# The order of logits, turned weights and value products on TensorE in a prompt's sparse attention

## The chip, the core and the metric

One core of a Trainium2 chip (trn2) runs the whole layer as one program. The metric is the device time of that one program, in microseconds (us), as the median of a few executions. Engines are named as in the profile: PE is TensorE (PEld its weight loads), ACT is ScalarE, DVE is VectorE, POOL is GpSimd, SP is SyncE. Each runs its own instructions in the order in which they are written and waits for the others through semaphores.

## What is computed

The program is one decoder layer for a prompt of 2048 tokens and a decoding batch: input projection, an RWKV mixer, a convolution mixer, sparse attention, an output projection and a gated feed-forward part. The change lies in the prompt's attention alone. Cut to what matters:

```python
# per block of 128 queries
score  = sum_h relu(qi_h . ki) * wi_h           # 4 indexer heads
sel    = the 256 keys with the highest score    # causal
logits = q . k * D**-0.5 + rel_bias             # 8 heads of 64, 2 key heads
p      = softmax(logits over sel)
o      = p @ v
```

## The kernel before

`attention_prompt` walks over 16 tiles of 128 queries. Tile `a` sees `keys(a)` = 128(a+1) keys. Work is cut into **slots** `(i, h)`, h = 0 to 7. In a slot of iteration i three tiles are in hand: tile a = i-2 has head h attended, tile i has its threshold searched (32 counting passes over the scores, in 8 shares, some on DVE, some on ACT, the last ones on ACT in iteration i+1), and tile n = i+1 is prepared (its q and k are normalised and turned in slot 2, its scores computed in chunks of 512 keys from slot 3 on). So the preparation ends with a = 12, the search on DVE with a = 13 and the search on ACT with a = 14; a = 15 has neither.

What TensorE does in a slot, in this order:

- **L**, the logits of the heads that come next: `ahead(a, h)` gives the next pair of heads (that of the next tile in slots 6 and 7). An even slot computes the key chunks 0 and 1 for both heads of the pair, an odd slot the chunks 2 and 3, which exist only from 1152 keys (tile 8) on. The two heads of a chunk go to different halves of the array's rows. They are written into a ring of four PSUM banks, which DVE empties (`reduce`, line 2768: adds mask and bias into `lg` and keeps the row's maximum `mxs`; line 2774 negates it).
- in slot 0 **O**, the turning of the last tile's outputs (line 2542), after DVE has divided them (line 2689).
- `act(scores)`: the last score chunk must have been read, since scores and turned weights share two PSUM banks.
- `attend`: keys come in groups of four tiles. **P** (line 2531) turns a group of weights through the identity, ACT copies it to `PT` (line 2635), **V** (line 2510) multiplies it by the values. `pv_order` gives P0 P1 V0 P2 V1 P3 V2 V3. P0 waits for **E**, the head's exponentials on ACT (line 2606). ACT writes the odd head's E right behind the first copy of an even slot, and the next even head's E at the end of an odd slot, behind its share of the search.
- in slot 2 **T**, the turning of the new q and k (lines 2567 to 2573); in slots 3 to 6 **S**, one score chunk (line 2510, operands kiT and qiT) in two halves, with ACT reading each half (line 2664).

All instructions on line 2510 are matmuls of the helper `mul`; they differ in their operands: kT,qT is L, V,PT is V, kiT,qiT is S.

The step counters of the semaphores are built from lists of names in the same order (`pe_n`), so an order is changed in two places.

Of the kernel before, what the change touches and what calls it, by code (L numbers as in the profile page):

```python
# [2228 lines left out]
def attention_prompt(nc, ident, t):  # L2229
# [5 lines left out]
    with ExitStack() as ctx:  # L2235
# [72 lines left out]
        def groups(a):  # L2308

            return [list(range(k, min(k + 4, a + 1))) for k in range(0, a + 1, 4)]  # L2310
# [18 lines left out]
        def ahead(a, h):  # L2329

            return (a, h // 2 + 1) if h // 2 + 1 < NH // 2 else (a + 1, 0)

        def half_chunks(a, half):

            return [(c, at, n) for c, (at, n) in enumerate(logit_chunks(a)) if c // 2 == half]
# [6 lines left out]

            return (len(logit_chunks(a)) - 1) // 2

        def logit_names(a, pair, half):

            return [f"L{a}_{pair}_{c}_{x}" for c, _, _ in half_chunks(a, half) for x in range(2)]

        def reduce_names(a, pair, half):

# [49 lines left out]
        for i, h, a, n in slots():  # L2400
            if a is not None:
                if a == 0 and h == 0:
                    pe_n += logit_names(0, 0, 0)
                    vec_n += reduce_names(0, 0, 0)
                    act_n += ["E0_0"]
                a2, pair = ahead(a, h)
                if a2 < QT:
                    pe_n += logit_names(a2, pair, h % 2)
                if h == 0 and a:
                    pe_n += [f"oT{a - 1}"]  # L2410
                pe_n += [f"{k}{a}_{h}_{g}" for k, g in pv_order(a)]
                act_n += ([f"o{a - 1}"] if h == 0 and a else [])
                for g, some in enumerate(copies_between(a, scalar_tests(i, h))[0]):
                    act_n += [f"e{a}_{h}_{g}"] + ([f"E{a}_{h + 1}"] if g == 0 and h % 2 == 0 else []) + scalar_test_names(some)
                vec_n += vector_test_names(i, vector_tests(i, h)[:1])
                if h == 0 and a:
                    vec_n += [f"rc{a - 1}", f"on{a - 1}"]
                if a2 < QT:
                    vec_n += reduce_names(a2, pair, h % 2)
            if n is not None:  # L2420
                if h == TURN:
                    pe_n += [f"Tq{n}", f"Tk{n}"]
                    vec_n += [f"{k}{n}" for k in ("r", "nq", "nk", "ni", "gq", "gi", "wi")]
                act_n += {0: [f"sq{n}"], 1: [f"std{n}"], TURN: [f"q{n}", f"k{n}"]}.get(h, [])
                if h == 1:
                    vec_n += [f"ss{n}"]
                c = scored(n, h, SCORE)
                if c is not None:
                    pe_n += [f"S{n}_{c}_{hp}" for hp in range(2)]
                    act_n += [f"R{n}_{c}_{x}" for x in range(4)]  # L2430
                c = scored(n, h, WEIGH)
                if c is not None:
                    vec_n += [f"A{n}_{c}_{x}" for x in range(4)]
                if h == NH - 1:
                    vec_n += [f"M{n}"]
            vec_n += vector_test_names(i, vector_tests(i, h)[1 if a is not None else 0:])
            act_n += scalar_test_names(copies_between(a, scalar_tests(i, h))[1] if a is not None else scalar_tests(i, h))
            if a is not None and h % 2 and ahead(a, h)[0] < QT:
                act_n += [f"E{ahead(a, h)[0]}_{2 * ahead(a, h)[1]}"]
            if 2 <= i - 1 < QT:  # L2440
                vec_n += {NH - 4: [f"{k}{i - 1}" for k in CLOSE], NH - 3: [f"{k}{i - 1}" for k in PICK]}.get(h, [])
            elif h == NH - 3 and 0 <= i - 1 < QT:
                vec_n += [f"mk{i - 1}"]
# [60 lines left out]
        @block.tensor  # L2504
        def _(pe):
            vec = lambda name: pe.wait_ge(*vec_s.at(name, 0))
            act = lambda name: pe.wait_ge(*act_s.at(name, 0))

            def mul(out, lhsT, rhs, start=True, stop=True):
                return pe.matmul(out, lhsT, rhs, start=start, stop=stop, skip_group_check=True)  # L2510

            def logits(a, pair, half):
                for c, at, n in half_chunks(a, half):
                    for x in range(2):
                        before = l_ring[f"L{a}_{pair}_{c}_{x}"][1]
                        if before:
                            vec(read(before))
                    for x in range(2):
                        name, r = f"L{a}_{pair}_{c}_{x}", slice(64 * x, 64 * x + 64)
                        mul(pb[l_ring[name][0]][:, 0:n], qT[r, a % 4, pair, :], kT[r, at:at + n]).then_inc(*pe_s.step(name))  # L2520

            def attend(a, h):
                for kind, g in pv_order(a):
                    name = f"{kind}{a}_{h}_{g}"
                    if kind == "P":
                        b, before = p_ring[name]
                        if before:
                            act("e" + before[1:])
                        act(f"E{a}_{h}")
                        for x, k in enumerate(groups(a)[g]):  # L2530
                            mm = pe.transpose(pb[4 + b][:, x * P:(x + 1) * P], lg[:, h, k * P:(k + 1) * P], ident)  # L2531
                    else:
                        b, _ = p_ring[f"P{a}_{h}_{g}"]
                        act(f"e{a}_{h}_{g}")
                        for x, k in enumerate(groups(a)[g]):
                            mm = mul(pb[6][:, HEADS[h] * D:(HEADS[h] + 1) * D], PT[:, b, x * P:(x + 1) * P], V[:, k, 64 * (h % 2):64 * (h % 2) + 64], k == 0, k == a)
                    mm.then_inc(*pe_s.step(name))

            def turn_outputs(a):
                vec(f"on{a}")  # L2540
                for b in range(4):
                    mm = pe.transpose(pb[7][:, b * P:(b + 1) * P], o_sb[:, 2 * b:2 * b + 2, :].rearrange("p h d -> p (h d)"), ident)
                mm.then_inc(*pe_s.step(f"oT{a}"))

            pe.wait_ge(v_ld, 16)
            scores = None
            for i, h, a, n in slots():
                if a is not None:
                    if a == 0 and h == 0:
                        logits(0, 0, 0)  # L2550

                    a2, pair = ahead(a, h)
                    if a2 < QT:
                        logits(a2, pair, h % 2)
                    if h == 0 and a:
                        turn_outputs(a - 1)
                    if scores:
                        act(scores)
                    attend(a, h)
                if n is not None and h == TURN:  # L2560
                    vec(f"gi{n}")
                    if a:
                        act(f"o{a - 1}")
                    if n:
                        act(f"k{n - 1}")
                    for b in range(4):
                        mm = pe.transpose(pb[7][:, b * P:(b + 1) * P], qkn[:, n % 2, b, :], ident)
                    mm.then_inc(*pe_s.step(f"Tq{n}"))
                    act(f"q{n}")
                    for b in range(2):  # L2570
                        pe.transpose(pb[7][:, b * P:(b + 1) * P], z[:, n % 2, 768 + b * P:768 + (b + 1) * P], ident)
                    pe.transpose(pb[7][:, 2 * P:3 * P], qkn[:, n % 2, 4, :], ident)
                    pe.transpose(pb[7][:, 3 * P:4 * P], kin[:, n % 2, :, :].rearrange("p a d -> p (a d)"), ident).then_inc(*pe_s.step(f"Tk{n}"))
                    act(f"k{n}")
                c = scored(n, h, SCORE)
                if c is not None:
                    at, m = chunks(keys(n))[c]
                    scores = f"R{n}_{c}_3"
                    for hp in range(2):

                        if c or hp:
                            act(f"R{n}_{c if hp else c - 1}_{1 if hp else 3}")
                        elif n:
                            act(f"R{n - 1}_{len(chunks(keys(n - 1))) - 1}_3")
                        for o in range(2):
                            mm = mul(pb[4 + o][:, 0:m], qiT[64 * o:64 * o + 64, hp, :], kiT[64 * o:64 * o + 64, at:at + m])
                        mm.then_inc(*pe_s.step(f"S{n}_{c}_{hp}"))
            turn_outputs(QT - 1)
# [925 lines left out]
```

## Time and profile before

| | |
|---|---|
| median of 3 runs | 5937.58 us (5937.07 to 5954.27) |
| the profiled execution | 5945.43 us, span 5943.8 us |
| mean granted TensorE clock | 0.848 of full speed |
| busy, share of the span | PE 82%, DVE 43%, ACT 32% |
| prompt attention in the span | 1735 to 3198 us |
| from its first attended tile on (a = 0 to 15) | 1770.0 to 3197.9 us |

A tile's stretch is taken from slot 0 of that tile to slot 0 of the next, at the store of the last tile's output. A row of the timeline gives start, duration, engine, line, operands and, in brackets, how long the engine sat idle before it and what released it. A granted clock of 0.50 is 1.2 GHz, one of 1.00 is 2.4 GHz. The fp32 matmuls L, V and S show two records each, the turnings P one: a group of four tiles is x4 in P and x8 in V, and L or S of one chunk for two heads is x4.

### The profile page before, as it was taken

To read this page: it belongs to the slowest core of one execution; us is meant where nothing else is said; L and a number is where in the kernel's file an instruction comes from. 1 tells how busy PE (TensorE), PEld (TensorE's weight loads), DVE (VectorE), ACT (ScalarE), POOL (GpSimd) and SP (SyncE) were. 2 spreads that over 40 slices of the span, in tenths; PEclk is the share of its full clock that TensorE was granted. 3 is DMA by queue.
4 is the path that set the end of the run, shared out by engine and by line. 5 is a ranking of instruction groups with operands and counts; after the bars stand their busy time and mean duration, and the time that the engine had idled before them with its cause. 6 is when DMAs were issued, how large, how long until landed. Compare 5 with 4: busy or idle time off the path is not lost. (4 is left out here: it accounts for less than half of the span.)

```text
span 5943.8 us, 68433 instructions
## 1 busy us (share of the span) xinstructions
PE 4890.8 (82%) x25340; PEld 3691.2 (62%) x25340; DVE 2526.8 (43%) x5235; ACT 1904.2 (32%) x3217; POOL 305.0 (5%) x473
## 2 busy tenths in 40 slices
PE   8999499998734566777776448888999999899999
PEld 4444388887612344545555135677888888787877
DVE  1111056765546776777861453323222222212133
ACT  1000033333326665666764432222111111101043
POOL 0000300000000000000001000010000000000000
PEclk9999589998855555666788768899999999999999
DMA  3110300000020000000002013443111111434321
GB/s 132 49 49 36 48 14 13 15 15 7 7 71 17 13 13 7 13 7 3 5 3 90 18 45 126 141 149 95 43 43 43 43 43 43 153 120 151 106 70 59
DMA packets 316997, 315.02 MB, mean 53 GB/s; under 512 B 145115, under 2 KB 266425, under 8 KB 310409
## 3 DMA queue, kind: packets, MB, share of 16 engines
q1 hardware_dynamic: 286713, 175.80, 11.0%
q0 software_dynamic: 30096, 136.76, 6.3%
q8 instruction: 112, 1.84, 0.1%
q14 instruction: 76, 0.62, 0.0%
HBM read 211.29 MB, written 102.33 MB: 53 GB/s over the span
## 5 line engine op out<-in xcount | busy, mean ns | idle before, releaser
L639 PE MATMUL fu_ps<-fu_h_hi,fu_w_lo 128*128 128x512 f32 (+1 forms) x1760 | 654.3, 372 | 34.9 <-DVE fu_h_lo L696 30.1
L640 PE MATMUL fu_ps<-fu_h_lo,fu_w_hi 128*128 128x512 f32 (+1 forms) x1760 | 653.5, 371 | 0.0
L641 PE MATMUL fu_ps<-fu_h_hi,fu_w_hi 128*128 128x512 f32 (+1 forms) x1760 | 652.2, 371 | 0.0
L2510 PE MATMUL ap_ps<-ap_V,ap_PT 128*128 128x64 f32 x2176 | 412.6, 355 | 216.7 <-ACT ap_PT L2635 216.1
L2510 PEld LDWEIGHTS ap_ps<-ap_V,ap_PT 128*128 128x128 f32 x2176 | 379.2, 263 | 270.7 <-ACT ap_PT L2635 270.6
L879 PE MATMUL fd_ps<-fd_w_lo,fd_a_hi 128*128 128x512 f32 (+1 forms) x1088 | 428.6, 394 | 21.5 <-DVE fd_w_lo L1010 18.1
L880 PE MATMUL fd_ps<-fd_w_hi,fd_a_lo 128*128 128x512 f32 (+1 forms) x1088 | 426.4, 392 | 0.0
L881 PE MATMUL fd_ps<-fd_w_hi,fd_a_hi 128*128 128x512 f32 (+1 forms) x1088 | 426.2, 392 | 0.0
L639 PEld LDWEIGHTS fu_ps<-fu_h_hi,fu_w_lo 128*128 128x128 f32 x1760 | 336.7, 191 | 93.8 <-issue 35.8
L640 PEld LDWEIGHTS fu_ps<-fu_h_lo,fu_w_hi 128*128 128x128 f32 x1760 | 336.6, 191 | 56.4
L641 PEld LDWEIGHTS fu_ps<-fu_h_hi,fu_w_hi 128*128 128x128 f32 x1760 | 336.2, 191 | 56.6
L271 PE MATMUL pi_psz<-pi_hT,pi_w 128*128 128x512 f32 (+1 forms) x880 | 341.0, 559 | 5.4 <-ACT pi_hT L236 5.4
L2531 PE MATMUL ap_ps<-ident,ap_lg 128*128 128x128 f32 x1088 | 223.9, 354 | 124.2 <-ACT ap_lg L2606 109.6
L2719 DVE TENSOR_SCALAR_CACHE_REDUCE ap_seen<-ap_sc,ap_srch 128x384 bf16<-128x384 f32 (+13 forms) x210 | 310.1, 1477 | 5.3
L2531 PEld LDWEIGHTS ap_ps<-ident,ap_lg 128*128 128x128 f32 x1088 | 174.0, 192 | 208.2 <-ACT ap_lg L2606 153.1
L2613 ACT ACTIVATE ap_sgn<-ap_sc,ap_srch 128x384 bf16<-128x384 f32 (+13 forms) x224 | 292.4, 1305 | 2.9
L672 ACT ACTIVATE fu_gpre<-fu_ps 128x512 f32<-128x512 f32 x88 | 52.5, 599 | 723.3 <-PE fu_ps L641 723.3
L271 PEld LDWEIGHTS pi_psz<-pi_hT,pi_w 128*128 128x128 f32 x880 | 171.5, 219 | 172.6 <-issue 171.7
L277 PE MATMUL pi_psz<-pi_w,pi_hT 128*128 128x512 f32 (+3 forms) x816 | 266.1, 489 | 0.0
L710 DVE TENSOR_SCALAR fu_gate<-fu_gpre,fu_cw 128x2048 f32<-128x2048 f32 x22 | 29.6, 1347 | 537.9 <-ACT fu_gprs L672 487.5
L1353 PE MATMUL rw_ps<-cv_up,cv_diag 128*128 (+1 forms) x1984 | 245.5, 276 | 0.0
L879 PEld LDWEIGHTS fd_ps<-fd_w_lo,fd_a_hi 128*128 128x128 f32 (+1 forms) x1088 | 202.5, 186 | 68.1 <-issue 18.1
(514 smaller groups left out, 8212.6 us busy)
## 6 DMA issues: line engine op xcount, KB each, us to landing
fd_x<-x SPq DMA_DIRECT2D x48, 512.0 KB, 4.6
aT<-fu_gate POOLq DMA_DIRECT2D x22, 1056.0 KB, 8.0
fu_w_raw<-in_ffn_up SPq DMA_DIRECT2D x44, 512.0 KB, 5.4
fd_a<-aT SPq DMA_DIRECT2D x32, 704.0 KB, 5.0
x<-fd_x POOLq DMA_DIRECT2D x32, 512.0 KB, 3.0
zT<-pi_zc POOLq DMA_DIRECT2D x44, 256.0 KB, 2.3
fd_w_raw<-in_ffn_down SPq DMA_DIRECT2D x10, 1024.0 KB, 11.7
za<-pi_za POOLq DMA_DIRECT2D x16, 546.0 KB, 3.2
```

The lines of the kernel that those rows point to most:

```text
L271: mm = pe.matmul(psz[:, bank, 0:n_tok], w[:, k, c * P:(c + 1) * P], hT[:, k, 0:n_tok], start=(k == 0), stop=(k == KD - 1))
L277: mm = pe.matmul(psz[0:n, bank, 0:m], hT[:, k, s * P:s * P + n], w[:, k, N_CM + at:N_CM + at + m], start=(k == 0), stop=(k == KD - 1))
L639: pe.matmul(out, wl, hh, start=(k == 0), stop=False)
L640: pe.matmul(out, wh, hl, start=False, stop=False)
L641: mm = pe.matmul(out, wh, hh, start=False, stop=(k == KD - 1))
L879: pe.matmul(out, a_hi[:, s, k, 0:n], w_lo[:, k, cols], start=first, stop=False)
L880: pe.matmul(out, a_lo[:, s, k, 0:n], w_hi[:, k, cols], start=False, stop=False)
L881: return pe.matmul(out, a_hi[:, s, k, 0:n], w_hi[:, k, cols], start=False, stop=last)
L2510: return pe.matmul(out, lhsT, rhs, start=start, stop=stop, skip_group_check=True)
L2531: mm = pe.transpose(pb[4 + b][:, x * P:(x + 1) * P], lg[:, h, k * P:(k + 1) * P], ident)
L2613: act.activation(sgn[:, 0:keys(g)], sc[:, g % 3, 0:keys(g)], ACT.Sign, bias=state[:, NCAND:NCAND + 1], accum_out=s2[:, 0:1]).then_inc(*act ...
L2719: dve.tensor_scalar(seen[:, 0:keys(i)], row, col(CAND), 0.0, ALU.is_ge, ALU.add, accum_out=got).then_inc(*vec_s.step(f"t{i}_{r}"))
```

## The change

The logits of the coming heads leave the front of the slot, except in slot 0. P0 and P1 are issued first, and one chunk (both heads) stands in front of each V, the rest in front of the last V. With four groups the order of an even slot turns from L(c0) L(c1) P0 P1 V0 P2 V1 P3 V2 V3 into P0 P1 L(c0) V0 P2 L(c1) V1 P3 V2 V3; with one group it turns from L P0 V0 into P0 L V0. Number, operands, PSUM banks and waits of the instructions are the same. ACT's and DVE's lists are not touched.

```diff
+        def logits_between(a, h):
+            a2, _ = ahead(a, h)
+            some = [chunk for chunk in half_chunks(a2, h % 2)] if a2 < QT else []
+            n = len(groups(a))
+            first = some if h == 0 else []
+            rest = [] if h == 0 else some
+            return first, [rest[g:g + 1] if g + 1 < n else rest[g:] for g in range(n)]
...
-            def logits(a, pair, half):
-                for c, at, n in half_chunks(a, half):
+            def logits(a, pair, some):
+                for c, at, n in some:
...
-            def attend(a, h):
+            def attend(a, h, between):
                 for kind, g in pv_order(a):
                     name = f"{kind}{a}_{h}_{g}"
+                    if kind == "V":
+                        logits(*ahead(a, h), between[g])
...
-                    a2, pair = ahead(a, h)
-                    if a2 < QT:
-                        logits(a2, pair, h % 2)
+                    first, between = logits_between(a, h)
+                    logits(*ahead(a, h), first)
                     if h == 0 and a:
                         turn_outputs(a - 1)
                     if scores:
                         act(scores)
-                    attend(a, h)
+                    attend(a, h, between)
```

## Rows read from the trace of the kernel before

**Rows 1.** The page's slices: TensorE's granted clock in tenths, 148.6 us each.

```profile
PEclk9999589998855555666788768899999999999999
```

In the next group the columns are the stretch, its length, busy time (and instructions) of PE, PEld, DVE, ACT and POOL, the granted clock, the share of the DMA engines and GB/s.

**Rows 2.** Busy time by stretch: tiles 0-3, 4-6, 7-11, 12, 13-14, 15.

```profile
1770.00:2015.50 245.50, 122.67 (x429) 74.30 (x427) 172.71 (x626) 145.45 (x379) 6.55 (x11) 0.52 0.05 14
2015.50:2279.10 263.60, 169.13 (x632) 116.08 (x631) 183.67 (x517) 160.24 (x348) 5.48 (x9) 0.54 0.04 11
2279.10:2822.20 543.10, 397.52 (x1636) 274.46 (x1636) 412.07 (x969) 345.75 (x630) 9.12 (x15) 0.62 0.03 8
2822.20:2941.80 119.60, 84.26 (x418) 57.35 (x419) 98.54 (x215) 81.12 (x138) 1.82 (x3) 0.74 0.01 4
2941.80:3131.40 189.60, 151.25 (x836) 110.65 (x834) 129.31 (x288) 132.36 (x205) 1.55 (x3) 0.78 0.01 4
3131.40:3197.90 66.50, 58.41 (x420) 48.85 (x420) 17.80 (x66) 31.92 (x47) 0.71 (x1) 0.95 0.02 5
```

**Rows 3.** Waits of the whole phase: us in total, times, longest.

```profile
PE ap_ps L2510 <- ACT ap_PT L2635: 216.1, 166, 5.5
ACT ap_PT L2635 <- PE ap_ps L2531: 161.1, 120, 8.6
PE ap_ps L2531 <- ACT ap_lg L2606: 109.6, 40, 5.8
PE ap_ps L2542 <- DVE ap_o L2689: 41.4, 14, 6.6
```

**Rows 4.** PE's timeline, tile 7: slot 4, start of slot 5.

```profile
2323.80 3.62 PE L2510 MATMUL ap_ps<-ap_kT,ap_qT 64*128 64x512 f32 x8
2330.11 1.32 PE L2531 MATMUL ap_ps<-ident,ap_lg 128*128 128x128 f32 x8 [2.68 <-ACT ap_lg L2606]
2331.43 3.68 PE L2510 MATMUL ap_ps<-ap_V,ap_PT 128*128 128x64 f32 x16
2335.03 2.08 PE L2510 MATMUL ap_ps<-ap_kiT,ap_qiT 64*128 64x512 f32 x4
...
2348.59 0.69 PE L2510 MATMUL ap_ps<-ap_V,ap_PT 128*128 128x64 f32 x2 [5.06 <-ACT ap_PT L2635]
```

**Rows 5.** ACT's timeline of the same slot 4.

```profile
2328.74 1.13 ACT L2606 ACTIVATE ap_lg<-ap_lg,ap_neg 128x1024 f32<-128x1024 f32 x1
...
2337.16 1.09 ACT L2664 ACTIVATE ap_rl<-ap_ps 128x512 f32<-128x512 f32 x2 [4.17 <-PE ap_ps L2510]
```

**Rows 6.** DVE's timeline, tile 7, slots 6 and 7.

```profile
2364.65 0.69 DVE L2768 CUSTOM_DVE_ANT_0 ap_lg<-ap_ps,ap_msk 128x512 f32<-128x512 f32 x1
...
2365.87 0.61 DVE L2768 CUSTOM_DVE_ANT_0 ap_lg<-ap_ps,ap_msk,ap_mxs 128x384 f32<-128x384 f32 x1
...
2378.68 0.69 DVE L2689 TENSOR_TENSOR ap_o<-ap_ps,ap_tot 128x512 f32<-128x512 f32 x1
```

**Rows 7.** PE's timeline: slot 6 of tile 7, then slot 4 of tile 3.

```profile
2362.99 1.94 PE L2531 MATMUL ap_ps<-ident,ap_lg 128*128 128x128 f32 x8 [3.93 <-ACT ap_lg L2606]
2364.76 3.67 PE L2510 MATMUL ap_ps<-ap_V,ap_PT 128*128 128x64 f32 x16
...
1985.76 1.97 PE L2510 MATMUL ap_ps<-ap_V,ap_PT 128*128 128x64 f32 x8 [0.69 <-ACT ap_PT L2635]
```

**Rows 8.** The granted clock in tile 11, slot 3: us, PE busy, PEclk.

```profile
2739.50:2743.70 4.20, 3.97 (x12) 0.50 0.00 0
2743.80:2747.10 3.30, 2.17 (x20) 1.00 0.02 5
```

**Rows 9.** PE's timeline of that stretch.

```profile
2739.49 2.08 PE L2510 MATMUL ap_ps<-ap_kT,ap_qT 64*128 64x512 f32 x4 [0.81 <-ACT ap_kiT L2654]
2741.50 1.97 PE L2531 MATMUL ap_ps<-ident,ap_lg 128*128 128x128 f32 x8
```

**Rows 10.** ACT in tile 13 (slot 1), PE in tile 15 (an even slot).

```profile
2955.66 1.08 ACT L2635 ACTIVATE ap_PT<-ap_ps 128x512 f32<-128x512 f32 x2 [2.41 <-PE ap_ps L2531]
...
3150.90 1.11 PE L2510 MATMUL ap_ps<-ap_V,ap_PT 128*128 128x64 f32 x8 [0.92 <-ACT ap_PT L2635]
```

More of the change, by code:

```diff
@@ L2343, in last_half, with logit_names @@
             return (len(logit_chunks(a)) - 1) // 2
-        def logit_names(a, pair, half):
-            return [f"L{a}_{pair}_{c}_{x}" for c, _, _ in half_chunks(a, half) for x in range(2)]
+        def logit_names(a, pair, c):
+            return [f"L{a}_{pair}_{c}_{x}" for x in range(2)]
+        def logits_between(a, h):
[5 more added lines that the diff above has]
+            return first, [rest[g:g + 1] if g + 1 < n else rest[g:] for g in range(n)]
         def reduce_names(a, pair, half):
@@ L2402, in attention_prompt @@
                 if a == 0 and h == 0:
-                    pe_n += logit_names(0, 0, 0)
+                    pe_n += [name for c, *_ in half_chunks(0, 0) for name in logit_names(0, 0, c)]
                     vec_n += reduce_names(0, 0, 0)
@@ L2406, in attention_prompt @@
                 a2, pair = ahead(a, h)
-                if a2 < QT:
-                    pe_n += logit_names(a2, pair, h % 2)
+                first, between = logits_between(a, h)
+                pe_n += [name for c, *_ in first for name in logit_names(a2, pair, c)]
                 if h == 0 and a:
                     pe_n += [f"oT{a - 1}"]
-                pe_n += [f"{k}{a}_{h}_{g}" for k, g in pv_order(a)]
+                for k, g in pv_order(a):
+                    if k == "V":
+                        pe_n += [name for c, *_ in between[g] for name in logit_names(a2, pair, c)]
+                    pe_n += [f"{k}{a}_{h}_{g}"]
                 act_n += ([f"o{a - 1}"] if h == 0 and a else [])
@@ L2549, in _ @@
                     if a == 0 and h == 0:
-                        logits(0, 0, 0)
-                    a2, pair = ahead(a, h)
-                    if a2 < QT:
-                        logits(a2, pair, h % 2)
+                        logits(0, 0, half_chunks(0, 0))
+                    first, between = logits_between(a, h)
+                    logits(*ahead(a, h), first)
                     if h == 0 and a:
```

## The prediction

> **What bounds the kernel now.** I read the page's clock line first: TensorE runs at about half speed just in the slices of the prompt's attention [rows 1]. The stretches by tile say that no engine is full there: of the 543.1 us of tiles 7 to 11 PE is busy for 397.5, DVE for 412.1, ACT for 345.8, and the clock is 0.62 [rows 2]. Only tile 15 is near to being PE's own (58.4 of 66.5 us, clock 0.95). The list of waits shows the rest as a relay between PE and ACT: V waits for ACT's copy in 166 places, 216.1 us in all, ACT waits for P in 120 places, 161.1 us, and P waits for the exponentials in 40 places, 109.6 us [rows 3]. The first of these is the wait that the change wants to fill. What counts is in which slots it lies, and what the logits hide where they stand now, so I went to the timelines.
>
> Slot 4 of tile 7 is the pattern of the even slots [rows 4, 5]. L of two chunks takes 3.62 us from 2323.80, ends near 2327.4, and PE then still waits for 2.68 us, until ACT's exponential of this head (2328.74 + 1.13) ends. P starts 0.24 us later at 2330.11. V follows with no wait in front of it, S follows V, and ACT has been idle for 4.17 us when it reads S at 2337.16. So in an even slot L lies in the shadow of ACT's search share and exponential, while P, V and S lie on the path: ACT's next share starts only when they are done. In the odd slot behind it V waits for 5.06 us, the largest piece of the 216.1, but what is late there is ACT's own search share, which stands in front of the copy. Moving L there buys nothing, and in tiles 0 to 7 an odd slot has no L at all.
>
> **Part 1: even slots 2 and 4.** E, not PE, sets the start of P in these slots (40 waits of P against 48 slots with h = 2, 4, 6 [rows 3]), so P starts when it did. Behind it stand now the same P, V and S plus L. One chunk of 512 keys for two heads costs about half of 3.62 to 3.79 us at 1.2 GHz, call the two 3.7 us, that is 0.46 us per 128 keys; what comes back is the wait of V for the first copy: 0.69 us in tile 3 and nothing in the slot of tile 7 [rows 4, 7]. I take 0.3 us from tile 4 on. Cost per slot at the low clock: 0.46(a+1) less 0.3 to 0.7, that is 0.1, 0.4, 0.8, 1.2 us in tiles 0 to 3, then 2.0, 2.5, 2.9, and 3.4 from tile 7 on (8 key tiles at most). Two slots each: 5 us for tiles 0 to 3, 15 for 4 to 6, 34 for 7 to 11. Nothing absorbs it: ACT waits for S (4.17 us before the row at 2337.16) and for T in slot 2.
>
> **Part 2: slot 6 and the end of a tile.** Here L belongs to the next tile's first pair, and DVE needs it for the work that ends with the output's division, for which PE waits 14 times, 41.4 us [rows 3]. In tile 7 DVE starts its reductions at 2364.65 and the second chunk's at 2365.87, and divides at 2378.68 [rows 6]; L lay ready long before. Now the first chunk comes after P: 2362.99 + 1.8 + 1.85 = 2366.6, 2.0 us late. The second comes after V0 (half of 3.67) and, with 384 keys, 1.4 us more: about 2369.9, 4.0 us late [rows 7]. PE's own delay there is hidden behind that. I take 4.3 us for each of tiles 7 to 11 (21 us), 2 for each of 4 to 6 (6 us), under 1 for each of 0 to 3 (3 us).
>
> **Part 3: tile 12.** It has the highest clock of the prepared tiles (0.74 [rows 2]), where L costs half; I take 6 us at the low clock, 3.5 with what follows.
>
> **Part 4: where it gains.** In tiles 13 and 14 there is no S and no T behind V. ACT is idle for 2.41 us in front of the first copy because L stands in front of P [rows 10]: that comes back, in about six slots of tile 13 (DVE, 83% busy there, allows some 6 us of it) and four of tile 14 (6 us with the tile's end). In tile 15 an even slot's V1 waits 0.92 us for a copy that stands behind an exponential [rows 10]; three such slots and 0.25 us elsewhere make 3 us. Together 15 us.
>
> Odd slots of tiles 8 to 12 stand at nothing: behind S, P must now wait some 1.2 us for ACT's reading of the scores, which L covered, but V behind it waits for ACT anyway (5.06 us in the row of tile 7). If that cover were gone, it is 1.2 less the saved L, under 1 us per slot, 10 in all.
>
> At the low clock throughout: 5 + 15 + 34 + 30 + 6 - 15 = **+75 us**.
>
> **Part 5: the clock.** In tile 11 one chunk of L (2.08 us) and the P behind it (1.97 us), with nothing else in the stretch of 4.20 us, were followed by a granted clock of 1.00 instead of 0.50, that is 2.4 GHz instead of 1.2 [rows 8, 9]. The new order puts P0 P1 and one chunk of L next to each other in every even slot. If the clock rises behind them, V (3.68), the second chunk (1.85) and S (2.08) run at twice the speed and give back up to 1.8 + 0.9 + 1.0 = 3.7 us [rows 4], all of a slot's 3.4. I count on it from tile 4 on, where P takes 1.3 us and more, and there only half the time: what I see in front of P today is L at a rising clock that is lost again in the wait for E. So: 1.8 us per slot for 2 and 4 in tiles 7 to 11 instead of 3.4, 3.3 per tile's end instead of 4.3, 15 instead of 21 us for tiles 4 to 6, 3.5 for tile 12. Sum: 8 + 15 + 18 + 16.5 + 3.5 - 15 = **+46 us**.
>
> The Trainium skill ("TensorE: Matmul & The Clock Gate", Part 4: PE-mode transpose) states that turnings through the identity do not count as activity for the clock. By that rule P next to L would raise nothing, and the sum would stay at +75 us. The row of tile 11 speaks against it, since L alone filled but half of the stretch ahead of the rise.
>
> **The base.** The profiled execution took 5945.43 us (span 5943.8), the median is 5937.58; +46 on the profiled one is 5991, on the median 5983. I shade it to 5980, for odd slots of tiles 8 to 12 whose V may run at the higher clock.
>
> **The rivals.** (a) The clock pays nothing back: +75, 5945.4 + 75 = 6020 in the profiled execution, 6012 as median. For it: 0.52 to 0.54 in tiles 0 to 6 although L of up to 3.6 us stands in every even slot. (b) The clock pays nearly all: slots 2 and 4 at 0.3 to 0.6 us, ends at 2.6: 7 + 10 + 16 + 2 - 15 = +20, less some 10 in the odd slots of tiles 8 to 12, where L beside P would let 3.7 us of V run in 1.9: about +8, so 5946. It decides if the clock is 0.8 or more in tiles 7 to 11. (c) Faster: the waits of V do come back, in even slots too. That needs E ready when PE arrives, as in tile 13; then each slot gains its 0.3 us to 2.4 us. With the 15 us of tiles 13 to 15 and 1 us in each of the 20 odd slots of tiles 8 to 12, and even slots at zero, it is -35: 5903. It decides if P's wait for E is under L's 3.7 us less V's wait; in tile 7 P waits 2.68 us on top of L, so P could have started no earlier than 2330.11. (d) DVE becomes the bound in tiles 7 to 12: chunks that come 4 to 5 us late also hold up the masks, for which I see slack today (DVE busy 412 of 543 us [rows 2]). One such delay per tile more, 5 us x 6: +76 to +105, up to 6040.
>
> **How the numbers follow.** My forecast (5962 to 5998) 0.50; (a) 0.20; (b) 0.14; (c) 0.08; (d) 0.08. Leaving out (c) and half of (d) and the far part of (b) the range is 5942 to 6025. A change of 0.3% (18 us) is about what a measurement of this kernel can tell from none. Below 5920: 0.07. Within 5920 to 5955: (b), and a little of (c), 0.16. Above: 0.77.
>
> **What would show it.** In slot 4 of tile 7: P still released by ACT's exponential, L in front of V with no wait between, ACT's wait for S up from 4.17 by 1.5 to 3.7 us. P's wait for the exponentials up from 109.6 by L's time, to 200 us or more; V's wait for the copy down by less than a third, the rest being that of odd slots. Tiles 13 to 15 shorter, all others longer; tiles 7 to 11 by 30 to 55 us. The prediction is wrong if P in even slots starts earlier than E before, if the clock in tiles 7 to 11 passes 0.8, or if DVE's wait at a tile's end does not grow.

## The result and the profile after

The changed kernel takes 6030.26 us (median of 4 runs, 6026.04 to 6045.11) against 5945.9 us for the kernel before (4 runs, 5937.07 to 5954.27): a ratio of 1.0147, 95% interval 1.0119 to 1.0174, some **84 us slower**. The forecast was 5980 us, range 5942 to 6025. The sign is right and the size is not: against a growth of 42 to 46 us, the measured one is about twice as large. Ratios leave out slow executions, of which there was one: of the 12 of the kernel with both cures and slots 6 and 7 in front, one took 6330.34 us, at a clock of 0.756.

The profiled executions have spans of 5943.8 and 6043.5 us, 99.7 us apart; the one after is the slowest of its four. Line numbers are 13 higher now: L2522 is L, V and S; L2545 is P, L2556 O, L2580 T, L2648 the copy to `PT`, L2619 E, L2677 the reading of scores, L2781 `reduce`, L2824 the last product of the normalising of the new k.

The page's clock line of the kernel after, for [rows 1]:

```profile
PEclk9999599998755556556678858898999999999999
```

Busy time by stretch, for [rows 2] (columns as there):

```profile
1770.00:2033.90 263.90, 125.21 (x424) 75.08 (x421) 173.15 (x626) 144.99 (x378) 6.55 (x11) 0.51 0.04 13
2033.90:2327.40 293.50, 159.97 (x630) 104.58 (x630) 185.23 (x519) 159.94 (x348) 5.48 (x10) 0.58 0.03 10
2327.40:2923.10 595.70, 393.17 (x1638) 257.86 (x1637) 413.61 (x969) 346.88 (x630) 9.14 (x16) 0.61 0.02 7
2923.10:3045.40 122.30, 88.90 (x422) 57.91 (x421) 98.52 (x213) 81.27 (x138) 1.82 (x4) 0.71 0.01 4
3045.40:3230.20 184.80, 153.47 (x836) 111.96 (x834) 129.75 (x288) 132.65 (x205) 1.51 (x2) 0.76 0.01 4
3230.20:3293.60 63.40, 56.11 (x420) 45.20 (x420) 18.29 (x66) 31.91 (x47) 0.77 (x2) 1.00 0.02 5
```

Against [rows 2] the stretches grew by 18.4 us (tiles 0 to 3), 29.9 (4 to 6), 52.6 (7 to 11) and 2.7 (12), and shrank by 4.8 (13 and 14) and 3.1 (15): 95.7 of the 99.7 us. The engines have the same number of instructions to run. In tiles 7 to 11 the clock is 0.61 against 0.62. That mean is a balance: by slots it rose in slots 2 and 4 and fell in slots 3, 5 and 7.

Waits of the whole phase after, for [rows 3]:

```profile
DVE ap_lg L2781 <- PE ap_ps L2522: 408.7, 97, 17.6
PE ap_ps L2545 <- ACT ap_lg L2619: 223.6, 48, 7.9
ACT ap_PT L2648 <- PE ap_ps L2545: 190.4, 125, 7.3
PE ap_ps L2522 <- ACT ap_PT L2648: 164.0, 87, 5.5
PE ap_ps L2556 <- DVE ap_o L2702: 40.3, 14, 6.4
PE ap_ps L2580 <- DVE ap_kin L2824: 30.3, 13, 3.2
```

V's wait for the copy fell by 52 us (216.1 to 164.0), which is what the change does. P's wait for the exponentials rose by 114 (109.6 to 223.6): L no longer fills it. Two rows tell of DVE. It waited for logits 43 times and 254.0 us before, 97 times and 408.7 us now. And the last row is new in size: T waits for DVE in 13 places, 30.3 us (one place and 2.8 us before). The prediction has no such wait.

Slot 2 of tile 7 shows it. PE's timeline of the kernel after:

```profile
2348.10 1.94 PE L2545 MATMUL ap_ps<-ident,ap_lg 128*128 128x128 f32 x8 [7.31 <-ACT ap_lg L2619]
2349.97 2.08 PE L2522 MATMUL ap_ps<-ap_kT,ap_qT 64*128 64x512 f32 x4
2351.98 1.24 PE L2522 MATMUL ap_ps<-ap_V,ap_PT 128*128 128x64 f32 x8
2353.15 1.13 PE L2522 MATMUL ap_ps<-ap_kT,ap_qT 64*128 64x512 f32 x4
2354.21 1.10 PE L2522 MATMUL ap_ps<-ap_V,ap_PT 128*128 128x64 f32 x8
2358.56 0.66 PE L2580 MATMUL ap_ps<-ident,ap_qkn 128*128 128x128 f32 x4 [3.24 <-DVE ap_kin L2824]
```

DVE's timeline of the same slot, and the row of ACT that waits behind T:

```profile
2352.19 0.69 DVE L2781 CUSTOM_DVE_ANT_0 ap_lg<-ap_ps,ap_msk 128x512 f32<-128x512 f32 x1 [7.76 <-PE ap_ps L2522]
...
2354.31 0.48 DVE L2781 CUSTOM_DVE_ANT_0 ap_lg<-ap_ps,ap_msk,ap_mxs 128x256 f32<-128x256 f32 x1 [0.81 <-PE ap_ps L2522]
...
2356.12 0.22 DVE L2807 RECIPROCAL ap_ss<-ap_ss 128x11 f32<-128x11 f32 x1
...
2358.28 0.22 DVE L2824 TENSOR_TENSOR ap_kin<-ap_kin,ap_gain 128x64 f32<-128x64 f32 x1
...
2359.25 0.60 ACT L2663 ACTIVATE ap_qT<-ap_ps 128x512 f32<-128x512 f32 x1 [7.81 <-PE ap_ps L2580]
```

The same slot in the kernel before, PE and DVE:

```profile
2299.44 1.94 PE L2531 MATMUL ap_ps<-ident,ap_lg 128*128 128x128 f32 x8 [3.60 <-ACT ap_lg L2606]
2301.22 3.67 PE L2510 MATMUL ap_ps<-ap_V,ap_PT 128*128 128x64 f32 x16
2304.68 1.06 PE L2567 MATMUL ap_ps<-ident,ap_qkn 128*128 128x128 f32 x4
...
2301.72 0.22 DVE L2811 TENSOR_TENSOR ap_kin<-ap_kin,ap_gain 128x64 f32<-128x64 f32 x1
```

Before, DVE had the new q and k ready at 2301.94, while T came at 2304.68, 5.24 us behind the start of P: 2.7 us to spare. In DVE's list `reduce` stands in front of the normalising. Now DVE sits idle for 7.76 us until the first chunk is there (2352.19), reduces both chunks, normalises, and is done at 2358.50. T comes 10.46 us behind the start of P. Here the clock did rise behind P and L (the second V takes 1.10 us and not 1.97), and PE was through with its whole list near 2355.3; all of it went into 3.24 us of waiting for DVE.

Slot 4 of tile 7, PE's timeline after, for [rows 4], and ACT's row for [rows 5]:

```profile
2383.58 1.94 PE L2545 MATMUL ap_ps<-ident,ap_lg 128*128 128x128 f32 x8 [6.09 <-ACT ap_lg L2619]
2385.45 2.08 PE L2522 MATMUL ap_ps<-ap_kT,ap_qT 64*128 64x512 f32 x4
2387.46 1.97 PE L2522 MATMUL ap_ps<-ap_V,ap_PT 128*128 128x64 f32 x8
2389.36 2.08 PE L2522 MATMUL ap_ps<-ap_kT,ap_qT 64*128 64x512 f32 x4
2391.36 1.97 PE L2522 MATMUL ap_ps<-ap_V,ap_PT 128*128 128x64 f32 x8
2393.26 2.08 PE L2522 MATMUL ap_ps<-ap_kiT,ap_qiT 64*128 64x512 f32 x4
...
2395.39 1.08 ACT L2677 ACTIVATE ap_rl<-ap_ps 128x512 f32<-128x512 f32 x2 [8.47 <-PE ap_ps L2522]
```

P is still released by E, L stands in front of V with no wait, and ACT's wait for S is 8.47 instead of 4.17 us, 4.3 more; 1.5 to 3.7 was forecast. Every row here is at the low clock, though P and a chunk of L stand side by side. It is not so in all tiles. Slot 4 of tile 10 in the same execution begins with the same order:

```profile
2737.33 1.94 PE L2545 MATMUL ap_ps<-ident,ap_lg 128*128 128x128 f32 x8 [4.61 <-ACT ap_lg L2619]
2739.20 2.08 PE L2522 MATMUL ap_ps<-ap_kT,ap_qT 64*128 64x512 f32 x4
2741.20 1.19 PE L2522 MATMUL ap_ps<-ap_V,ap_PT 128*128 128x64 f32 x8
...
2745.43 1.13 PE L2522 MATMUL ap_ps<-ap_kiT,ap_qiT 64*128 64x512 f32 x4
```

Here the clock rose behind L, and V (1.19 instead of 1.97 us) and S (1.13 instead of 2.08) ran at the high level. Slot 4 had a granted clock of 0.50 in tiles 7, 8 and 9 and was 4.3, 4.5 and 3.7 us longer than before; in tiles 10 and 11 it had 0.91 and 0.90 and was 1.8 and 2.3 us shorter.

### The profile page after: what moved, and what is told of

The parts are those of the page before. It is cut to its first block and busy times, and to the rows that moved or that the text cites. A ratio compares the mean times of both kernels' runs of the same rounds, so it can differ in the third digit from the quotient of the medians.

```text
span 6043.5 us, 68438 instructions
## 1 busy us (share of the span) xinstructions
PE 4887.8 (81%) x25340; PEld 3663.1 (61%) x25340; DVE 2531.4 (42%) x5235; ACT 1905.9 (32%) x3217; POOL 305.1 (5%) x473
## 5 line engine op out<-in xcount | busy, mean ns | idle before, releaser
L2522 PEld LDWEIGHTS ap_ps<-ap_V,ap_PT 128*128 128x128 f32 x2176 | 361.0, 252 | 318.1 <-ACT ap_PT L2648 260.6
L2522 PE MATMUL ap_ps<-ap_V,ap_PT 128*128 128x64 f32 x2176 | 396.4, 343 | 164.3 <-ACT ap_PT L2648 164.0
L2545 PE MATMUL ap_ps<-ident,ap_lg 128*128 128x128 f32 x1088 | 235.0, 368 | 251.8 <-ACT ap_lg L2619 223.6
L2545 PEld LDWEIGHTS ap_ps<-ident,ap_lg 128*128 128x128 f32 x1088 | 185.5, 201 | 306.3 <-ACT ap_lg L2619 257.4
```

## The experiments

A slot's length is taken here from its first copy on ACT (to `PT`) to the same copy of the next slot; the last slot of tile 15 ends at the start of its own last copy. The table gives, for the profiled execution of each kernel, the change of these lengths against the kernel before, summed over the 16 tiles, and beside it the change of the median in the timed runs.

| kernel | slot 0 | 1 | 2 | 3 | 4 | 5 | 6 | 7 | sum | timed |
|---|---|---|---|---|---|---|---|---|---|---|
| the change | -8.1 | 1.0 | 36.0 | -2.7 | 13.3 | 7.9 | 21.9 | 26.9 | 96.3 | +84 |
| slot 2 alone | 0.1 | -1.2 | 44.8 | 2.8 | 3.5 | 1.4 | 3.3 | -1.9 | 52.8 | +54 |
| slot 4 alone | 0.4 | 0.3 | -0.8 | -2.5 | 9.9 | 3.6 | 14.4 | -6.1 | 19.3 | +22 |
| slot 6 alone | 0.5 | -0.4 | -1.3 | 3.4 | 0.1 | -2.1 | 24.2 | 15.4 | 39.8 | +39 |
| odd slots alone | -5.7 | 5.4 | -9.1 | -1.6 | -6.9 | 5.7 | -8.9 | 27.5 | 6.4 | +5 |
| q, k normalised first | -8.1 | 0.9 | 5.1 | -1.9 | 1.2 | 7.7 | 16.3 | 31.5 | 52.7 | +71 |
| chunks together | -5.5 | 4.3 | 24.8 | 0.4 | -4.2 | 5.2 | 7.2 | 22.1 | 54.4 | +47 |
| both of these | -5.5 | 5.3 | -5.8 | 2.1 | -6.2 | 5.1 | 5.5 | 22.4 | 23.0 | +15 |
| both, slots 1 to 5 alone | -8.1 | 3.1 | -3.9 | 0.8 | -9.3 | 7.7 | 4.4 | -2.0 | -7.3 | -8 |

**Where it is lost: one kind of slot at a time.** Four kernels move the logits in slot 2, in slot 4, in slot 6 or in the odd slots, and leave them in front elsewhere. For slot 2 (the others have `h == 4`, `h == 6`, `h % 2`):

```diff
-            first = some if h == 0 else []
-            rest = [] if h == 0 else some
+            first = [] if h == 2 else some
+            rest = some if h == 2 else []
```

> The logits are moved in slot 2 of every tile alone; everywhere else they stand in front as before. In the changed kernel slot 2 is 45 us longer over tiles 0 to 11, and 9 us shorter over tiles 12 to 15. Theory A (DVE's queue): in slot 2 DVE reduces the logits before it normalises the q and k of the tile to come, and T waits for these; so the slot pays L and then DVE's chain. The move alone costs the same here: +36 us (30 to 42) against the kernel before, and PE's wait for DVE in front of T stands in 11 or more tiles. Rival B (PE's time alone, as the prediction had it): L less V's wait, 27 us in tiles 0 to 11 less 9, +18 us, and no wait of PE for DVE in front of T. Rival C (the slots don't add up, since each slot's lateness shows only when the others are late too): under +10 us.

Measured: 5985.15 us against 5931.09, ratio 1.0082 (1.0065 to 1.0099), +54. Slot 2 grew by 44.8 us, and T waits for DVE in this row of the phase's waits:

```profile
PE ap_ps L2580 <- DVE ap_kin L2824: 28.0, 12, 3.2
```

So 28 of the 44.8 us stand in front of T. Moving the logits in the one slot costs more than half of the whole change, and more than theory A (30 to 42) and either rival expected; the rest of the +54 lies behind it, 7.1 us of it in tile 15.

> The logits are moved in slot 4 alone. In the changed kernel slot 4 is 21 us longer over tiles 0 to 9 and 8 us shorter over tiles 10 to 15. Here no preparation of q and k stands behind the reduction on DVE. Theory A: PE's time alone, where E is late; +13 us (8 to 20). Rival B (every even slot costs what slot 2 costs): +36 us. Rival C (the clock falls more, since less stands next to S): tiles 10 and 11 no longer gain, +20 us or more.

Measured: 5953.1 us, 1.0032 (1.0021 to 1.0044), +22. That is a little above theory A's 8 to 20 and inside rival C's 20 or more; slot 4 itself grew by 9.9 us. As rival C has it tile 10 no longer gained there (+3.6 us), while tile 11 still did (-2.2). Which tiles gain is another set than in the change: slot 4 had a clock of 0.79, 0.92 and 0.91 in tiles 7, 9 and 11, and 0.50 and 0.58 in tiles 8 and 10, with the same order in it. Slot 6 grew by 14.4, of which 10.6 lie in tiles 12 and 13; what links the two slots there I have not followed.

> The logits of the next tile's first pair are moved in slot 6 alone; slot 7 keeps its own in front. In the changed kernel slots 6 and 7 together are 49 us longer. Theory A (DVE's chain to the tile's end starts late): most of it belongs to the late chunks of slot 6, +35 us (28 to 45), with PE's wait for the outputs as long as in the changed kernel. Rival B (half of it belongs to slot 7, whose chunks then stand behind P too): +25 us or less here, and the rest shows with the odd slots.

Measured: 5970.22 us, 1.0062 (1.0045 to 1.0079), +39, with slots 6 and 7 together at 39.6. The tile's end costs what lateness of the next tile's first logits would: the prediction's Part 2 has 30 us.

> The logits are moved in the odd slots alone, which have some from tile 7 on. Theory A: nothing in tiles 7 to 12 apart from slot 7 at the tile's end (where DVE waits for them), and a gain in tiles 13 and 14, where ACT no longer waits for L before its first copy: 0 us (-8 to +8). Rival B (slot 7's chunks cost half of what slots 6 and 7 show together): +15 to +25 us. Rival C (V's wait in odd slots is really filled): -20 us or more.

Measured: 5935.83 us, 1.0010 (1.0001 to 1.0020), +5. The odd slots are nearly free, but not because nothing happens: slots 0, 2, 4 and 6 get shorter by 30.6 us, and slot 7 gives 27.5 back, all of it in tiles 10 to 14 (3.5, 6.5, 3.5, 9.5 and 8.4 us). Either DVE sets the end there, so that time won earlier in a tile is lost at it, or the next tile's chunks 2 and 3, which slot 7 computes, come too late. The last pair of runs decides between the two.

The four cost 54 + 22 + 39 + 5 = 120 us one by one, and 84 together. Chunks that are both late at one tile's end would delay it once; slots 6 and 7 cost 39.6 and 18.7 us in the two runs and 48.8 together. How the rest of the difference arises is not shown.

**What T waits for.** The changed kernel with one step moved in DVE's list: in slot 2 the normalising of q and k stands in front of `reduce`. PE's and ACT's lists are untouched.

```diff
+                    if n is not None and h == TURN:
+                        prepare(n)
...
-                if n is not None and h == TURN:
-                    zi, qn = z[:, n % 2, :], qkn[:, n % 2, :, :]
...
```

`prepare` holds the steps that are taken out below, from the reciprocal to `wi`; the names in `vec_n` are moved with it.

> The changed kernel with one thing more: in slot 2 DVE normalises the q and k of the tile to come before it reduces the logits, not behind. TensorE's order is that of the changed kernel. Theory A (DVE's queue is what made slot 2 dearer than L): the wait of T for DVE (41 us, 15 times) goes, slot 2 is 15 to 20 us longer than before the change instead of 45 over tiles 0 to 11, and the kernel takes 59 us more than before the change (50 to 68) instead of 84. Rival B (PE's time alone made slot 2 long, the wait for DVE is its shadow): nothing moves, +84 us.

Measured: 6003.6 us (5982.95 to 6008.79), 1.0120 (1.0106 to 1.0135) over the kernel before, +71. That lies between theory A's 50 to 68 and rival B's 84. The profiled execution was the fastest of the four. In it slot 2 went from +36.0 to +5.1 us, and of T's wait for DVE one wait of 1.4 us is left in the phase instead of 13 with 30.3 us. (The expectations count this wait from 1735 us on, with the preparation that runs ahead of tile 0.) So the mechanism of theory A is there. Its worth in the median is smaller, 13 us: the three other executions are 20 us and more above the profiled one, at a mean clock of 0.844 to 0.845 instead of 0.852.

That profile shows one thing more. Slot 4, where nothing was changed, went from +13.3 to +1.2 us. In tile 7 PE's rows are those of the changed kernel, with the same 6.09 us of idle time in front, and yet the clock rose:

```profile
2354.86 1.94 PE L2548 MATMUL ap_ps<-ident,ap_lg 128*128 128x128 f32 x8 [6.09 <-ACT ap_lg L2622]
2356.72 1.85 PE L2525 MATMUL ap_ps<-ap_kT,ap_qT 64*128 64x512 f32 x4
2358.50 1.11 PE L2525 MATMUL ap_ps<-ap_V,ap_PT 128*128 128x64 f32 x8
...
2361.63 1.13 PE L2525 MATMUL ap_ps<-ap_kiT,ap_qiT 64*128 64x512 f32 x4
```

In this execution slot 4 had 0.69 to 0.93 in each of tiles 7 to 11. So the new order does get the higher clock in slot 4, in some tiles and executions and not in others, and part of what slot 2 won here is that clock too.

> The kernel before, with DVE's normalising of q and k in slot 2 put before the reduction of the logits. Theory A: before the change the reduction had its logits in time in most tiles, so T waited for DVE for 13 us in three tiles only; 3 to 10 us less. Rival B: the reduction now comes later by 3 us in each tile, and the exponential behind it too: 5 us more or worse.

The same step in the kernel before: 5934.56 us, 1.0001 (0.9992 to 1.0009), neither the gain of theory A nor the loss of rival B. Where the logits are early, the order on DVE is worth nothing. So what the previous kernel wins is the repair of a new wait, and no gain of its own.

**What the clock does.** The changed kernel with all chunks of a slot (two in an even one) in front of V0, behind P0 and P1:

```diff
-            return first, [rest[g:g + 1] if g + 1 < n else rest[g:] for g in range(n)]
+            return first, [rest if g == 0 else [] for g in range(n)]
```

> The changed kernel, but both chunks stand in front of V0, none in front of V1. PE's work and its place behind P are the same; the second chunk reaches DVE earlier by V0 and a later P. Theory A (DVE's lateness sets slot 2 and the tile's end): slots 2, 6 and 7 get shorter by up to 1.8 us each where there is a second chunk (tiles 4 to 12), in all 15 us less than the changed kernel, +70 us (60 to 78). Theory A' (the prediction's clock): P and 3.7 us of logits without a gap raise the granted clock in tiles 7 to 11 from 0.61 to 0.7 or more, and slot 4 gets shorter too: +50 us or less. Rival B (PE's time alone): the same as the changed kernel, +84 us.

Measured: 5979.51 us (5976.92 to 5981.33), 1.0075 (1.0061 to 1.0090), +47, so 37 us better than the change. Tiles 7 to 11 and slot 4 of tile 7 on PE:

```profile
2314.40:2879.60 565.20, 364.24 (x1638) 248.53 (x1637) 412.92 (x969) 347.03 (x630) 9.11 (x15) 0.64 0.03 8
```

```profile
2372.37 3.56 PE L2522 MATMUL ap_ps<-ap_kT,ap_qT 64*128 64x512 f32 x8
2375.86 2.00 PE L2522 MATMUL ap_ps<-ap_V,ap_PT 128*128 128x64 f32 x16
2377.79 1.13 PE L2522 MATMUL ap_ps<-ap_kiT,ap_qiT 64*128 64x512 f32 x4
```

With two chunks in one piece the granted clock rises during the second one, and V takes 2.00 instead of 3.94 us, S 1.13 instead of 2.08. Slot 4 turns from +13.3 to -4.2 us, at 0.70 to 0.91 in each of tiles 7 to 11. PE is busy for 364 us in tiles 7 to 11 instead of 393, with the same number of instructions. The changed order has the same effect in some slots; here it comes in every one, and all four executions lie within 5 us, at a mean clock of 0.851 to 0.854 against 0.843 to 0.847. Theory A' had the time (+50 or less), but its 0.7 or more in tiles 7 to 11 was not reached (0.64). The 37 us are not the clock's alone: the second chunk also reaches DVE sooner, and 19.5 us of the profiles' difference lie in slots 6 and 7, where DVE's lateness sets the length. How the two causes divide there is not shown. In slot 4 the 17.5 us go with V and S at the high level. Slot 2 still costs 24.8 us, and T still waits for DVE, 24.3 us in the phase: the clock does nothing for DVE's queue.

> Two cures in one kernel: both chunks of logits stand together between P1 and V0 (as in e7, +47 us), and in slot 2 the vector engine normalises the next tile's q and k before it reduces the logits (as in e6). Theory A (most of what slot 2 still costs in e7, 24.8 us, is the turning T waiting for the vector engine's late normalising): the wait of T falls from 34.9 us to 15 or less, slot 2 costs 0 to 10 us in all, and the kernel stands at +20 to +35 us over the kernel before; what is left is the tiles' ends (slots 6 and 7, about 29 us). Theory B (in e7 the rest of slot 2 is TensorE's own time for logits that now stand behind E): the wait of T falls but slot 2 keeps 18 us or more, and the kernel stands at +40 to +50.

Both at once: 5954.05 us (5948.96 to 5958.5, 10 runs), 1.0025 (1.0015 to 1.0035), +15. Of T's wait for DVE 1.4 us are left, slot 2 is at -5.8 us, and the kernel is 5 us below the range of its theory A. Slot 2 of tile 7:

```profile
2318.51 1.94 PE L2548 MATMUL ap_ps<-ident,ap_lg 128*128 128x128 f32 x8 [7.31 <-ACT ap_lg L2622]
2320.38 3.79 PE L2525 MATMUL ap_ps<-ap_kT,ap_qT 64*128 64x512 f32 x8
2324.10 2.22 PE L2525 MATMUL ap_ps<-ap_V,ap_PT 128*128 128x64 f32 x16
2326.15 0.61 PE L2583 MATMUL ap_ps<-ident,ap_qkn 128*128 128x128 f32 x4
```

T follows V without a wait, 7.64 us behind the start of P instead of 10.46. With the chunks together, normalising first is worth 32 us (from +47 to +15), about the 31 us that slot 2 gets shorter in the profiles. The clock in tiles 7 to 11 is 0.67. The two cures take back 69 of the 84 us, and nearly all that is left of the slots' cost is the tiles' ends, 27.9 us in slots 6 and 7.

**Away from P.** The same two chunks together, but in front of the slot's last V (`if g == n - 1`), with no cure on DVE:

> Both chunks of logits stand together, but in front of the last V of the slot (P0 P1 V0 L L V1 with two groups) and so no longer next to the turnings P. Theory A (e7 was cheaper than the changed kernel since P and two chunks of L side by side raise the granted clock; the row of V between them keeps it low): the clock in tiles 7 to 11 is 0.62 or less, slot 4 costs 10 us or more in all again, and the kernel stands at +80 to +110 us over the kernel before. Theory B (e7 was cheaper only since the vector engine got the second chunk earlier): here the second chunk comes no later than in the changed kernel and the first one V0 later, so +80 to +95 with slot 4 as in the changed kernel (13.3 us), the clock having no part. Theory C (it is enough that the two chunks stand together, next to P or not): +45 to +60, clock 0.64 in tiles 7 to 11.

Measured: 6172.33 us, 1.0392 (1.0366 to 1.0417), +234. All three expectations missed the size. They reckoned with two groups of keys; from tile 8 on there are three and four, and the last V is the very end of the slot. Tiles 8 to 15 hold 170 of the 242 us, slot 1 among them, where no T stands. Waits of ACT in its phase:

```profile
ACT ap_lg L2619 <- DVE ap_neg L2787: 80.8, 18, 8.2
ACT ap_rl L2677 <- DVE ap_sc L2834: 63.8, 11, 7.2
ACT ap_ss L2660 <- DVE ap_ss L2803: 21.2, 6, 4.4
```

166 us of waiting of ACT for DVE, over whatever stands behind `reduce` there: the row maximum that E needs, the weighing of the scores, the sum of squares. So T was only the first to notice. The clock of tiles 7 to 11 is 0.57, as theory A has it, but with DVE late everywhere this run doesn't tell whether L must stand next to P or only in one piece. That is left open.

**The gains of the last tiles.** The kernel before with the new order in slots 1 to 5 of tiles 12 to 15 alone:

> The logits are moved in slots 1 to 5 of tiles 12 to 15 alone. Theory A: there ACT is idle before the first copy because L stands in front of P, and neither T nor the end of a tile stands behind: 10 us less than the kernel before (5 to 15). Rival B (the clock or DVE takes it back, as in tile 15 of the run with slot 2 alone): 0 us.

Measured: 5938.3 us (12 runs), 1.0009 (1.0001 to 1.0018): no gain. In its profile tiles 13 and 14 are 7.3 us shorter, tile 12 is 3.4 and tile 15 is 6.5 us longer (69.3 against 62.8 us). The rows of tiles 13 and 14 and of tile 15:

```profile
2937.50:3119.40 181.90, 141.15 (x835) 102.20 (x834) 129.28 (x286) 132.09 (x205) 1.52 (x2) 0.84 0.01 4
3119.40:3188.60 69.20, 63.91 (x405) 52.23 (x403) 17.91 (x67) 31.27 (x46) 0.75 (x1) 0.84 0.02 5
```

Tile 15 ran at 0.84 where [rows 2] have 0.95. After the change, with the same order in this tile, it ran at 1.00. PE is busy for 63.9 of 69.2 us here, so the clock decides the length, and a small gain ahead of it can be lost in it.

**A version without the losses.** Both cures, and the logits of slots 6 and 7 back in front; then also those of the odd slots (`front = h not in (2, 4)`):

```diff
-            first = some if h == 0 else []
-            rest = [] if h == 0 else some
+            front = h in (0, 6, 7)
+            first = some if front else []
+            rest = [] if front else some
```

> The kernel with both cures (e10, +15 us timed, +23 in its profiled run, of which slots 6 and 7 hold 27.9), and the logits of slots 6 and 7 back in front: so slots 1 to 5 alone are changed, with q and k normalised first and both chunks together. Theory A (what e10 still costs is the lateness of the next tile's first logits at each tile's end): slots 6 and 7 fall from +28 to between 0 and +10 us, slots 0 to 5 stay at about -5, and the kernel stands at -12 to +5 us against the kernel before, which the measurement tells apart from e10 (+15). Theory B (slot 7's growth in tiles 10 to 14 is the vector engine being full, whatever stands in slot 6; e4 showed it with the odd slots alone): slots 6 and 7 keep 15 us or more and the kernel stands at +8 to +18.

> As e12, and the odd slots' logits back in front too: slots 2 and 4 alone are changed, with both chunks together and q and k normalised first. Theory A (with TensorE's extra time given back by the clock and the vector engine's queue mended, logits behind P in an even slot cost nothing, and they gain where P comes earlier in tiles 12 to 14): slots 2 and 4 together at -12 to 0 us and the kernel at -10 to +5. Theory B (logits behind E still lengthen the even slots): +8 to +20. If A holds here and in e12, none of the changed order's slots gives anything that the end of the program sees.

Measured: 5934.98 us for the first against 5942.84 (23 runs), 0.9982 (0.9974 to 0.9991), 8 us faster and the fastest kernel of this study; 5943.85 us for the second, 1.0003 (0.9994 to 1.0012). In the first, slots 6 and 7 fell from 27.9 to 2.4 us, so those ends were logits that came late for the next tile, and not a full DVE (theory A). For the 27.5 us that slot 7 gave back in the run of the odd slots this is the likely reading too. The clock in tiles 7 to 11 is 0.65:

```profile
2285.20:2823.50 538.30, 368.52 (x1638) 256.74 (x1637) 412.11 (x969) 346.85 (x630) 9.14 (x15) 0.65 0.03 8
```

In both, slots 2 and 4 cost nothing over the 16 tiles: -13.2 and +0.9 us. The two kernels differ in the odd slots alone; the 9 us between them lie mostly in tiles 13 and 15, and tile 15's length also moves with the clock, as the run before shows. The most that any version of the change gave is this 0.2%, under the 0.3% that the prediction called the least to be told from none.

## Why the prediction came out as it did

**Right.** The relay was read rightly: E releases P in the even slots, so L behind P lengthens the slot (48 waits of P for E, 223.6 us, forecast 200 or more), V's wait fell by less than a third (24%), and all tiles to 12 got longer. Tiles 14 and 15 got shorter; tile 13 stayed as it was. The sign follows from this step.

**The terms side by side.** Change in us, by slots of the profiled executions. The prediction gives one figure for tiles 4 to 6 with the clock counted; its 6 us of clock are taken off slots 2 and 4 here.

| | forecast (+46) | the same at the low clock (+75) | measured |
|---|---|---|---|
| slot 2, tiles 0 to 11 | 16 | 27 | 43.9 |
| slot 4, tiles 0 to 11 | 16 | 27 | 18.1 |
| slots 6 and 7, tiles 0 to 11 | 25.5 | 30 | 36.4 |
| the other slots, tiles 0 to 11 | 0 | 0 | 3.5 |
| tile 12 | 3.5 | 6 | 2.4 |
| tiles 13 to 15 | -15 | -15 | -7.9 |
| sum | 46 | 75 | 96.4 |

**Wrong: Part 1, slot 2.** This is the step that failed. It says "Nothing absorbs it: ACT waits for S [...] and for T in slot 2", and prices both slots at PE's time for L. It never asks what stands behind `reduce` in DVE's list in slot 2, and so puts T's wait for DVE at nothing. The slot cost 43.9 us where the forecast has 16, and T's wait grew by 27.5 us, from 2.8 to 30.3. Already in tiles 1 to 3, priced at 0.4 to 1.2 us, slot 2 grew by 3.3 to 3.9. That the wait is DVE's order and not PE's time is shown from both sides: with the normalising first all of it but 1.4 us goes, and most of the slot's cost with it (13.6 us are left in tiles 0 to 11 of that favourable execution, near the 16 priced for L itself), while the same step in the kernel before does nothing. Rival (d) had DVE in it, and its +76 to +105 holds the measured growth, but it put the harm on the masks of tiles 7 to 12.

**Mis-sized: the tiles' ends, the last tiles, the odd slots.** The ends (Part 2) cost 36.4 us against 25.5. In tiles 7 to 11 they took 21.0, which is Part 2's price at the low clock (21) and not the 16.5 with Part 5's share off; in tiles 4 to 6 it was 11.4 instead of 6. The share that Part 5 took off there did not come. Part 4's gains were 8 us instead of 15: tile 13 won 9.8 us in slots 0 to 6 and lost 9.8 in slot 7, to the next tile's late logits. Part 4 has only one sentence on the tile's end, for tile 14; with slots 6 and 7 in front tile 13 is 5.8 us shorter. The odd slots of tiles 8 to 11, put at nothing, cost about 3.

**Part 5, the clock.** It took 29 us off, counting on the higher clock in half of the cases. In slot 4 that came out: 18.1 us measured, 16 forecast, 27 at the low clock throughout, with the clock up in tiles 6, 10 and 11 (0.70, 0.91 and 0.90) and at 0.50 in tiles 4, 5, 7, 8 and 9. One row [rows 8, 9] was thin ground for it, and the half was a guess; another execution could have given more or less, as the 0.69 to 0.93 of the kernel with the normalising first shows. In slot 2 the clock rose too (the second V took 1.10 us), but the time went into T's wait for DVE. At the tiles' ends it gave nothing. So rival (a), the clock paying nothing back, is nearer in time (+75) for the wrong reason: its slot 4 is 9 us too dear, and it too lacks T's wait for DVE. The mean clock of tiles 7 to 11, by which rivals (a) and (b) were to be told apart, does not tell it: 0.62 before and 0.61 after, with slots 2 and 4 up and slots 3, 5 and 7 down. And that tiles 7 to 11 grew by 52.6 us, within the 30 to 55 named, is in part luck: slot 2 took 19.7 there against 9 forecast.

The Trainium skill ("TensorE: Matmul & The Clock Gate", Part 4: PE-mode transpose) says that the clock gate doesn't rise for turnings, which it doesn't count as busy in the same way; by that rule, the prediction says, Part 5 would have been nothing. The clock did rise behind P and one chunk of L in tile 10 and did not in tile 7, so the rule is neither shown nor refuted by these runs.

## What to carry to other kernels

Before an operation is put later on one engine, follow its result: list what its consumer's engine has in line behind it, and who waits for each of those. Here logits that came later made DVE late with the next tile's q and k, which have nothing to do with them, and normalising these first cured it. And look at one kind of slot in several tiles, and if possible in several executions, before saying what an order does to the clock: here slot 4 of tile 7 alone says that the new order never gets the higher clock, and slot 4 of tile 10 alone says that it does.

## What the runs showed of the hardware

- The same order on PE, in the same slot (slot 4 of tile 7), behind the same 6.09 us of idle time, had a granted clock of 0.50 in the changed kernel, of 0.69 with the normalising first and of 0.79 with slot 4 alone moved. What decides it was not found.
- Two chunks in one piece (3.56 us) were followed by V at the high clock (2.00 us for 16 matmuls) in that slot, and slot 4 was at 0.70 to 0.91 in each of tiles 7 to 11. The total work is equal; PE's busy time in tiles 7 to 11 fell from 393 to 364 us with it, and to 350 (clock 0.67) with the DVE cure added.
- One kernel's executions differ with the mean clock: "q, k normalised first" took 5982.95 us at 0.852 and 6003 to 6009 at 0.844 to 0.845. A single profile can so be 20 us from the median, a quarter of the effect studied.
- Tile 15, with the same order in two kernels, ran at a clock of 0.84 in one (new order in tiles 12 to 15 alone) and 1.00 in the other (the changed kernel): 69.3 and 59.6 us from first copy to last. What decides this was not found.
